# At a tile seam the first row pair overwrites the sums, and turning stands behind the next part

**Profiler page.** One profiled execution on the slowest core, in us unless ns is written; L12 is line 12 of the kernel. 1 busy time (PEld: TensorE's weight loads), 2 busy tenths in 40 slices (PEclk: granted clock), 3 DMA queues, 4 the chain that ended last, 5 costly groups with the idle time before them and its releaser, 6 DMA issues.

```text
span 2519.0 us, 28267 instructions
## 1 busy us (share of the span) xinstructions
PE 1745.2 (69%) x10284; PEld 866.4 (34%) x10284; DVE 1540.6 (61%) x3946; ACT 647.1 (26%) x1689; POOL 876.5 (35%) x775
## 2 busy tenths in 40 slices
PE   5998877765676865765665788986566765655555
PEld 2555622321343432322221455653333321211112
DVE  2225556667676766557576677765356667667753
ACT  2260312221341432221212352332112221122111
POOL 0000243534343333334444343233134444344441
PEclk8999898987788887777777799998688878677777
DMA  8883599999799999799999799989589999799994
GB/s 299 334 314 154 225 421 421 421 421 411 317 421 421 413 403 418 313 421 421 421 421 417 311 411 417 370 363 417 205 339 421 416 421 419 318 421 421 421 420 194
DMA packets 136361, 940.29 MB, mean 373 GB/s; under 512 B 19168, under 2 KB 21728, under 8 KB 22432
## 3 DMA queue, kind: packets, MB, share of 16 engines
q0 software_dynamic: 110592, 805.36, 77.6%
q1 hardware_dynamic: 17856, 126.37, 12.6%
q10 hardware_dynamic: 7776, 6.77, 0.9%
HBM read 935.81 MB, written 2.63 MB: 373 GB/s over the span
## 4 chain that ended last, share of the span: by engine, by line
DMA 38%; PE 35%; DVE 13%; POOL 4%; issue 4%; ACT 4%; ACTq 1%; SPq 0%; DVEq 0%
DMA arena<-in_peer_uv,idx 36%; PE psum L1233 16%; DVE arena L1651 6%; POOL arena L441 4%; PE psum L929 4%; PE psum L982 3%; PE psum L1164 2%; PE psum L1207 2%; ACT diag L805 2%; PE psum L1255 2%; PE psum L1222 2%; PE psum L894 1%; PE psum L916 1%; PE psum L1319 1%; DMA slabs<-in_ada_w 1%
## 5 line engine op out<-in xcount | busy, mean ns | idle before, releaser
L441 POOL DMA_INDIRECT arena<-in_peer_uv,idx x768 | 872.5, 1136 | 1598.1 <-PE psum L1233 1123.1
L1233 PE MATMUL psum<-arena,diag 64*64 64x512 f32 x6144 | 957.1, 775 | 651.7 <-ACT diag L805 651.6
L1651 DVE SCALAR_TENSOR_TENSOR arena<-arena,xtok 128x1024 f32<-128x1024 f32 x768 | 928.9, 1224 | 668.0 <-DMA arena<-in_peer_uv,idx 660.5
L1233 PEld LDWEIGHTS psum<-arena,diag 64*64 64x64 f32 x6144 | 303.9, 174 | 1230.3 <-issue 1228.6
L798 ACT ACTIVATE gelu<-dots 128x4 f32<-128x4 f32 x192 | 39.5, 206 | 1111.9 <-DVE arena L1651 1111.7
L805 ACT ACTIVATE diag<-ident,wts 128x64 f32<-128x64 f32 x768 | 204.3, 336 | 366.8 <-DVE wts L1662 366.8
L929 PE MATMUL psum<-arena,slabs 128*128 128x384 f32 x288 | 98.4, 502 | 9.8 <-DVE arena L1748 6.5
L798 ACT ACT_TABLE_LOAD x61 | 78.3, 1283 | 1.1
L1222 PE MATMUL psum<-zrow 1*128 1x512 f32 x48 | 40.8, 1022 | 52.0 <-ACT slabs L563 52.0
L929 PEld LDWEIGHTS psum<-arena,slabs 128*128 128x128 f32 x288 | 55.9, 196 | 49.7 <-issue 13.3
L1651 DVE DVE_READ_ACCUMULATOR arena<-arena,xtok 128x1 f32 x768 | 62.9, 82 | 0.0
(11 more groups left out here) (267 smaller groups left out, 1828.3 us busy)
## 6 DMA issues: line engine op xcount, KB each, us to landing
slabs<-in_ada_w SPq DMA_DIRECT2D x33, 1024.0 KB, 7.6
area<-in_peer_wq SPq DMA_DIRECT2D x12, 1024.0 KB
arena<-in_peer_wq SPq DMA_DIRECT2D x12, 1024.0 KB
arena<-in_peer_uv,idx POOLq DMA_INDIRECT x768, 11.5
area<-in_gla_w_in SPq DMA_DIRECT2D x12, 1024.0 KB
arena<-in_gla_w_in SPq DMA_DIRECT2D x12, 1024.0 KB
keys<-in_ada_w SPq DMA_DIRECT2D x8, 1024.0 KB, 8.3
area<-in_ada_w SPq DMA_DIRECT2D x7, 1024.0 KB, 7.0
```

The lines of the kernel that those rows point to most:

```text
L441: pool.indirect_dma_start(row[n % RS], None, rows_of, bass.IndirectOffsetOnAxis(ap=rows[:, j:j + 1], axis=0)).then_inc(row_in[n % RS], 16)
L1233: mm = pe.matmul(acc[i][o:o + HALF, half * 512:(half + 1) * 512], diag[(n + k) % DS][a:a + HALF, :], row[(n + k) % RS][a:a + HALF, D + hal ...
L1651: ins = dve.scalar_tensor_tensor(row[n % RS][:, 0:D], row[n % RS][:, 0:D], 1.0, xtok[:, t * D:(t + 1) * D], ALU.mult, ALU.mult, accum_out= ...
```

**Starting point.**

| what | before |
|---|---|
| time, median of three runs (lowest to highest) | 2517.98 us (2516.24 to 2521.56) |
| time of the profiled execution | 2520.77 us |
| span of its profile | 2519.0 us |
| mean granted TensorE clock | 0.824 |
| busy: TensorE / weight load / VectorE / ScalarE / GpSimd | 69% / 34% / 61% / 26% / 35% |
| DMA over the span | 373 GB/s |
| GpSimd's wait for TensorE ahead of gathers (L441) | 1123.1 us in 242 waits, longest 33.1 us |
| GpSimd's wait for new indices from VectorE | 316.0 us in 8 waits, the first 276.9 us long |
| turning (L1255), start of the first and of the last matmul | 652.3 us, 2499.0 us |

**Computes.**

```python
def peer(xm, wq, k1, k2, u_tab, v_tab):          # 8 heads, 128 keys per half, top 16, 16384 experts, f32
    xt = xm.reshape(-1, D)
    q = (xt @ wq).reshape(T, PEER_HEADS, 2, PEER_HALF)
    s1 = jnp.einsum('thd,hnd->thn', q[:, :, 0], k1)
    s2 = jnp.einsum('thd,hnd->thn', q[:, :, 1], k2)
    v1, i1 = lax.top_k(s1, PEER_TOPK)
    v2, i2 = lax.top_k(s2, PEER_TOPK)
    ...                                          # the best 16 of the 256 sums: sc and expert numbers eid
    gate = jax.nn.softmax(sc, axis=-1)
    def block(args):                             # 128 tokens
        xb, eb, gb = args
        ub = jnp.take(u_tab, eb, axis=0)
        act = jax.nn.gelu(jnp.einsum('td,thkd->thk', xb, ub))
        vb = jnp.take(v_tab, eb, axis=0)
        return jnp.einsum('thk,thkd->td', gb * act, vb)
```

**Change tried.** Clearing goes: the first pair of each tile writes the sums with `start=True`, behind the copy of the sums before. `turn` runs behind the pairs of the next tile's first part instead of ahead of them, and ScalarE's copy stands between that part's gelu and its diagonals. In the GLA of the sample the turning of the normalised tokens (`turn_tokens`) moves into `late_queries`, whose first two heads start one part sooner and the others two; the indices of the first two sample blocks are chosen one part sooner, and VectorE weighs the part before the sample's first tile ahead of that tile's first dot product.

```diff
 def query_slot(s, h):
-    return BASE[s] + (32 if s == 0 else 28 + (h == 0)) + 3 * h
+    if s == 0:
+        return BASE[s] + 32 + 3 * h
+    return BASE[s] + (28 + 2 * h if h < 2 else 32 + 3 * (h - 2))
...
-                       (NB + PH - 1, 3): NB + PH, (NB + PH, 2): NB + PH + 1, (NB + PH + 1, 1): NB + PH + 2})
+                       (NB + PH - 1, 2): NB + PH, (NB + PH, 1): NB + PH + 1, (NB + PH + 1, 1): NB + PH + 2})
...
@@ ScalarE
+            def tokens_copy(s, i):
+                act.wait_ge(sem("rt_mm"), i + 1 + s * BY_PROMPT["rt_mm"])
+                act.activation(xtok_of[s][:, i * 512:(i + 1) * 512], bank[4 + i % 2], ACT.Copy).then_inc(sem("rt_ev"), 1)
             def late_queries(s):
...
                 for h in range(PH):
                     start = query_slot(s, h)
+                    if s and h == 1:
+                        yield start
+                        tokens_copy(s, 0)
+                        tokens_copy(s, 1)
                     yield start + 1
...
+                    if s and h == 1:
+                        tokens_copy(s, 2)
+                        tokens_copy(s, 3)
+                    if h or not s:
+                        yield start + 2
...
                         act.activation(gelu[r][:, p], dots[r][:, p], ACT.Gelu_apprx_tanh
                                        ).then_inc(sem("gelu_ready"), 1)
+                        if step % 32 == 0 and step:
+                            tile_sum(step // 32 - 1)
                         act.wait_ge(sem("w_ready"), step + 1)
...
-                        if step % 32 == 0 and step:
-                            tile_sum(step // 32 - 1)
                         slots.run(step)
...
@@ TensorE, late_queries: behind the queries of h == 1, and behind the scores of h == 0
+                    if s and h == 1:
+                        turn_tokens(s, 2)
+                        turn_tokens(s, 3)
...
+                    if s and h == 0:
+                        turn_tokens(s, 0)
+                        turn_tokens(s, 1)
...
                 def pair(n):
...
+                    first = n % (PH * TOPK) == 0
+                    if first and n:
+                        pe.wait_ge(sem("acc_ev"), 2 * (n // (PH * TOPK)))
...
-                                           start=False, stop=True, skip_group_check=True)
+                                           start=first, stop=True, skip_group_check=True)
...
                 def turn(k):
                     pe.wait_ge(sem("acc_ev"), 2 * (k + 1))
-                    if k < DEPTH * NT - 1:
-                        clear()
...
+                        banks_free(s)
+                        pe.wait_ge(sem("rt_ev"), 2 * TILES[s] + s * BY_PROMPT["rt_ev"])
...
-                    if step % 32 == 31:
-                        turn(step // 32)
+                    if step % 32 == 0 and step:
+                        turn(step // 32 - 1)
                     slots.run(step)
+                turn(DEPTH * NT - 1)
...
@@ VectorE
                     b, i = divmod(step, len(PARTS))
                     q = b % 4
+                    if b == NB + PH and i == 0:
+                        finish(held)
+                        held = None
                     for k in range(4):
                         dot(4 * step + k)
```

More of the change, by code:

```diff
@@ L122, in psum_uses @@
     at[27] = ["ss3"]
-    at[29] = [f"rt{i}" for i in range(2 * TILES[s])]
     return [name for slot in sorted(at) for name in at[slot]]
 DONE_BY = {"ss": "gsd_ready", "z": "z_ev", "la": "la_ev", "qk": "qk_ev", "v": "v_ev", "kt": "kt_ev", "att": "att_ev",
-           "u": "gla_state", "o": "o_ev", "g": "g_ev", "oss": "o_sd", "out": "out_ev", "rt": "rt_ev"}
+           "u": "gla_state", "o": "o_ev", "g": "g_ev", "oss": "o_sd", "out": "out_ev"}
 BY_PROMPT = {"gsq_ready": 16, "gss_ready": 2, "gsd_ready": 2, "gxn_ready": 8, "gh_ready": 16, "qk_mm": 8, "qk_ev": 8,
@@ L748, in gla @@
                 modulate_part(3)
[L749 to L753, removed]
+                if s == 0:
+                    yield at + 30
+                    tokens_copy(s, 0)
[3 more added lines that the diff above has]
+                act.activation(xtok_of[s][:, i * 512:(i + 1) * 512], bank[4 + i % 2], ACT.Copy).then_inc(sem("rt_ev"), 1)
             def late_queries(s):
@@ L763, in late_queries @@
                         act.activation(qT[half][:, 0:n], bank[6 + half][:, 0:n], ACT.Copy).then_inc(sem("q_ev" + q), 1)
-                    yield start + 2
+                    if s and h == 1:
[3 more added lines that the diff above has]
+                        yield start + 2
                     for half in range(2):
@@ L1073, in head_norm @@
                     mm.then_inc(gs("oss_mm"), 1)
[L1075 to L1080, removed]
                 yield at + 1
@@ L1141, in gla, with banks_free, turn_tokens @@
                 sum_squares(3)
[L1142 to L1145, removed]
+                if s == 0:
+                    yield at + 29
+                    pe.wait_ge(gs("gh_ready"), 2 * C + past("gh_ready"))
+                    turn_tokens(s, 0)
+                    turn_tokens(s, 1)
+            def banks_free(s):
+                for last in ROOMS[s][2]:
+                    said, count = done_after(s, last)
+                    pe.wait_ge(sem(said), count)
+            def turn_tokens(s, i):
+                t, half = divmod(i, 2)
+                if i == 0:
+                    banks_free(s)
+                elif i >= 2:
+                    pe.wait_ge(sem("rt_ev"), i - 1 + s * BY_PROMPT["rt_ev"])
+                for k in range(4):
+                    mm = pe.transpose(bank[4 + i % 2][:, k * P:(k + 1) * P], hseg[s][:, half * 4 + k, t * P:(t + 1) * P],
+                                      ident[:, :])
+                mm.then_inc(sem("rt_mm"), 1)
             def late_queries(s):
@@ L1153, in late_queries @@
                     if h == 0:
-                        for last in ROOMS[s][2]:
-                            said, count = done_after(s, last)
-                            pe.wait_ge(sem(said), count)
+                        banks_free(s)
                         pe.wait_ge(keys_in, 16 * (s + 2))
@@ L1218, in scores @@
                     mm.then_inc(sem("s_mm0"), 1)
[L1220 to L1223, removed]
                 def pair(n):
```

**Estimate beforehand.** The prediction took the expert mixer as bound by row gathers, losing 108 us at five seams. Gains of 54 us at plain seams plus 22 at the fourth made 76, shaded to 71: 2518 - 71 = 2447 us, range 2425 to 2480.

**Outcome.** The kernel now needs 3.3% less time.

The changed kernel takes 2437.29 us (median of four runs, 2431.46 to 2442.54) beside 2517.24 us (median of four runs of the kernel before): 80 us less. The measured ratio is 0.9671, 95% interval 0.9647 to 0.9695, which of 2517.24 us makes some 83. The profiled execution has a span of 2440.7 us, and a mean granted TensorE clock of 0.836.

A forecast was written before the change was run, and what follows sets the result against it.

The forecast's parts named there:

- the pairs could start some 16 us sooner at a plain seam: First, second, third and fifth seams: with the copy early, diagonals end at about 643.3 and pairs start there, 16 us sooner.
- The four plain seams: First, second, third and fifth seams, losing 15.6, 16.2, 16.5 and 15.4 us; 14, 12, 14 and 14 us were to come back.
- the second seam: Second tile change: 12 us of its 16.2 us loss was to come back, since queries follow turning at once there.
- The copy was to fit into ScalarE's wait for the weights: At a plain seam: ScalarE copies the sums while waiting for weights, so the diagonals end at about 643.3.
- Turning was to delay the second part by up to 7 us: At a plain seam: with clearing gone, turning still holds back the new tile's second part by up to 7 us.
- The fourth seam: Seam where the queue idled 26.41 us for the new tile's indices: half of 44.6 us, 22, was to come back.
- The indices were read as 8 us sooner: At the fourth seam: scores one part sooner should bring the new tile's indices some 8 us sooner.
- The feared waits: At the fourth seam: earlier queries wait for the same part's modulation, and VectorE waits for their scores; no separate size given.
- The 5 us taken off for other waits: Whole kernel: the 76 us sum of gains was shaded to 71, since other waits may fill part.
- The way to the other side: Turning and queries dry the queue; earlier queries hold engines, some 12 us more at fourth seam: 2530 us; slower given 0.04.

**Why the forecast held, and where its steps missed.**

A seam is the change from one tile of 128 tokens to the next. There ScalarE copies the old tile's sums out, and TensorE turns (transposes) them; before the change it also cleared the banks, and did both ahead of the new tile's first row pairs, whose matmuls free the row buffers that the gathers need. "The seam part" below is what the change does to copy, clearing and turning; "the earlier queries" is the rest of it, by which the sample's queries, scores and indices come sooner in layer 1.

**The main cause.** The kernel is bound by its row gathers (421 GB/s in most slices between seams), and with ten row buffers the transfers run dry at a seam when the new tile's first pair is late by more than the transfers under way cover. The change moves that pair from 17.07 us behind its first diagonals to 0.84 us at the first seam, and the queue's wait there falls from 20.32 to 1.55 us. Between the last gather that still had a free buffer and the one that needs the first freed buffer, the DMA engines were busy for 0.46 to 0.51 of the time at the five seams before, and for 0.95 to 1.02 after. The five seams, each taken over the same 48 gathers, become 12.2, 16.3, 11.1, 29.6 and 12.7 us shorter: 81.9 us, beside 80 by the medians (2517.24 to 2437.29 us) and some 83 by the measured ratio (0.9671, interval 0.9647 to 0.9695).

**It is lateness that counts, not which work makes it.** Seven kernels beside the one before were measured, with parts of the change taken singly, put back or kept. Sorted by the gap ahead of the gather that needs the first freed buffer, the seam lengths follow nearly one line, whatever caused the gap: at the second seam gaps of 25.1, 22.6, 18.1, 13.5, 13.1, 9.1, 8.3 and 7.6 us went with 141.5, 140.6, 135.0, 130.6, 127.9, 125.8, 124.6 and 125.2 us. From 18.1 to 25.1 the seam costs 6.5 us for 7.0 of gap; below about 9 it costs nothing. The gap lies inside the stretch that is measured, so a cost of one for one says that nothing behind it makes the time good. At the third seam the last free gap is about 11 us, at the fifth about 6. So there is a slack, but no single number of it.

**Which part brought it.** Because of that slack the parts don't add up. Taken from the changed kernel one at a time, and counted in one trace each from the first gather to the last, the absence of clearing is worth 28.2 us (22.9 at the seams, 3.8 at the first tile), the earlier queries 17.7 (6.5 at the seams, 8.0 between the fourth and the fifth), turning behind the part 10.5 (7.8 at the seams), the early copy 4.2 (2.1 at the seams). By the medians of the times these are 27, 17.5, 15 and 0.6 us. Clearing alone taken from the kernel before gives 33.9 us at the seams (ratio 0.9872, interval 0.9836 to 0.9908); the seam part without the queries 75.4; the queries alone 18.0. The largest single part is thus that clearing goes. The copy's and turning's places count mostly together: with clearing gone, a late copy and turning ahead of the pairs cost 41.5 us at the five seams (697.0 against 655.5 us of seam lengths, both without the earlier queries), 23.6 of them at the four plain ones, where each put back alone into the changed kernel cost 2.1 and 7.8 at all five. What the earlier queries, the turning of the tokens and the earlier choices do singly was not measured.

**The forecast's steps.** It said 2447 us, 2425 to 2480, against 2437.29 measured.

- That the pairs could start some 16 us sooner at a plain seam was right: 16.2 us at the first.
- The four plain seams were taken as 14, 12, 14 and 14 us, 54 in all; they gave 12.2, 16.3, 11.1 and 12.7, or 52.3. The sum held, the second seam did not: it was marked down because queries follow turning at once, and it gave most. Before the change it had the longest gap of the plain seams (25.1 us), so there was most to win, and behind turning and the queries the queue waited 5.27 us there, less than the 8.04 us at the first seam.
- The copy was to fit into ScalarE's wait for the weights. It nearly did: it waited 1.03 us for TensorE's last pair of the old tile and ended at 649.19, 0.59 us behind the weights, which came between 648.44 and 648.60. Put back behind the diagonals, the copy made the five seams only 2.1 us longer.
- Turning was to delay the second part by up to 7 us, as it took before. It took 3.79 us at each of the five seams.
- The fourth seam was the term that was mis-sized: 22 us, half of what its two slices lost, where 29.6 came. The indices were read as 8 us sooner; counted from the gather 8 ahead of the tile, the tile's first gather starts 37.5 us on instead of 48.4, 10.9 us sooner. The feared waits came, but small: the earlier queries waited 5.29 us for the modulation, and the queue's wait for the pairs behind them rose from 8.55 to 12.81 us. With the earlier queries alone that seam was 15.6 us shorter, with the seam part alone 24.5, with both 29.6; up to the fifth seam it is 18.6, 19.5 and 32.6 us. Both are less than their sums: the two parts shorten one stretch.
- The 5 us taken off for other waits did not show: outside the five seams the gathers took 2.3 us less, not more.
- The way to the other side, in which turning and queries between the first two parts dry the queue as before, did not come about. While TensorE turned, the DMA share was 0.99 to 1.03 at the five seams, where it had been 0.07 or less before. Turning put ahead of the pairs again cost 7.8 us over five seams.

**What fell on the way.** The view that turning's place is the heart of the change asked for 3 to 6 us at each seam; 1.0 to 2.7 were measured. The time of that kernel, 2452.64 us with runs from 2444.91 to 2460.08, does not decide it: it is 15 us above the changed kernel's, and where the trace's 10.5 us and these 15 part is open. A slack of 4 us everywhere explained the first seam (1.8 us for clearing that ends 5.3 us behind its start) and not the others (4.6 to 5.7 us). Why the last free gap is 6 us at one seam and 11 at another was not isolated.

**What to carry to other kernels.**

When a ring of buffers feeds a bandwidth-bound stream, ask at each seam when the first buffer is freed, and put everything else, however necessary, behind that instruction; a start flag on the first accumulating matmul saves the clearing that would stand before it. Price such changes by the delay of that one instruction less a slack, not by the sum of the work moved: parts that share a delay hide each other, so take each away singly from the final kernel before calling it the cause. Comparing two traces by the start of the same numbered transfer gives each stage its own number, free of differences in the start-up; look past the end of the stage too, as a loss can move there: with copy, clearing and turning changed but not the sample's queries, 5.0 us were lost again between the fourth seam and the fifth.

**What the runs showed of the hardware.**

The same 32 matmuls of turning took 7.09 us at each of the five seams before, at a granted clock of 0.50 (of 2.4 GHz, so 1.2 GHz), and 3.79 us at each in the new order, directly behind the pairs, at 1.00. Before the change, at the first seam, TensorE had stood idle for 5.13 us ahead of clearing, and the clock fell in that wait (a mean of 0.72 over it, 0.50 from its end). It did not rise again while TensorE cleared and turned, although the engine was busy for all of those 14.21 us, at each of the five seams; it rose in the pairs behind (0.59 from 659.30 to 663.60 us, 1.00 from 663.60 to 668.00). Turning was therefore a smaller burden in its new place than the 7 us that the forecast charged for them. The Trainium skill's page "TensorE: Matmul & The Clock Gate", section "Part 1: The HAM clock gate", says of this clock that "the default state is throttled, and activity releases the throttle"; this trace agrees for the idle stretch and the pairs, and differs for clearing and turning, which kept TensorE busy at 0.50.

In this case's traces 48 clearing matmuls, 40.8 us of TensorE's time, are gone from the changed kernel, while the pairs' matmuls take what they took (957.1 us before, 954.9 after). That a first matmul can take over the clearing is stated by the Trainium skill's page "PSUM — Partial Sum Buffer", section "The four PSUM rules": a matmul with the first flag set overwrites its output elements instead of adding to them.
